# Two of five token tiles gather rows of v and get their expert inputs in a separate pass over u

### What is the reference?

```python
# h: 640 x 1024, after a norm; sub_keys1, sub_keys2: 128 x 128; expert_u, expert_v: 16384 x 1024
qry = (h @ w_pq).reshape(n, 8, 2, 128)                  # 8 heads, two halves
v1, i1 = top_k(qry[:, :, 0] @ sub_keys1.T, 16)
v2, i2 = top_k(qry[:, :, 1] @ sub_keys2.T, 16)
top_s, top_pos = top_k(v1[..., :, None] + v2[..., None, :], 16)      # of 256 sums
idx = take(i1 * 128 + i2, top_pos)                      # 128 experts of each token
gate = softmax(top_s)                                   # per head
act = gelu(einsum('td,tkd->tk', h, expert_u[idx])) * gate
out = einsum('tk,tkd->td', act, expert_v[idx])
x = x + out
```

### What was edited?

The five token tiles are divided: ND = 3 dense tiles and SPARSE = 2 others (TD = 384 and TS = 256 tokens).

- Expert inputs: an early pass over all 128 tiles of u computes z for the 256 sparse tokens only (24 matmuls of 256 columns a tile), with gelu, and stores 128 x 256 values a tile in `g_dram`. A second pass over u computes z for the 384 dense tokens (24 matmuls of 384 columns), two blocks ahead of their outputs. Nothing is read back from `g_dram` for the dense tokens.
- The choice is made for all five token tiles. One-hot matrices, dense gates and `w_dram` exist for the three dense ones only. For the other two, DVE makes lists of row numbers and element numbers.
- Outputs of dense tokens: 6 groups a block in place of 10.
- Outputs of sparse tokens: for each of a token's 128 choices POOL issues two indirect DMAs for 128 tokens at a time, one that fetches the gelu value from `g_dram` (128 elements of 4 bytes) and one that fetches the row of v (128 rows of 4 KB). DVE multiplies values and gates (`coefficients`) and adds each row, scaled by its token's coefficient, to X (`add_row`). That is 256 indirect DMAs of each kind and 256 `add_row`s; a block has 8 of each. Eight rows can be in flight (`vrow`).
- POOL subtracts for 136 tiles of u (all early ones and the first 8 of the second pass), DVE for the other 120.
- Early tiles are LEAD = 40, then three rounds of 24 with one dense token tile's choice each (transposes after tile 14 of a round, a gate batch after each of the next 8), then TAIL = 16. ACT does the exponential of the fourth token tile in the TAIL and that of the fifth after it, and then waits for both lists before it goes on.

The diff, cut to its core:

```diff
+SPARSE = 2
+ND = NT - SPARSE
+TD = ND * P
+TS = SPARSE * P
+NTG = TD // TG
-AHEAD = 20
-NA = AHEAD * EB
-TAIL = 2 * EB
-LEAD = NA - 12 * NT - TAIL
+ROUND = 24
+PICK = 14
+LEAD = 40
+TAIL = NK - ND * ROUND - LEAD
+VSLOTS = 8
...
# PE
+            def expert_tile(k, n, cols, first=False):
                 pe.wait_ge(u_sp, n + 1)
                 if not first:
-                    pe.wait_ge(z_ge, n - 1)
+                    pe.wait_ge(z_ge, n - 3)
+                for kk in range(KT):
+                    for x, (a, b) in enumerate(((0, hhi), (0, hlo), (1, hhi))):
+                        mm = pe.matmul(PS[:, k % 4, 0:cols.stop - cols.start], u16[:, k % 4, a, kk, :], b[:, kk, cols],
+                                       start=(kk == 0 and x == 0), stop=(kk == KT - 1 and x == 2))
...
+            for k in range(TAIL):
+                early_tile(k, NK - TAIL + k)
+            for k in range(2 * EB):
+                z_tile(k, k)
+            pe.wait_ge(wg_ev, CREDIT + TD // 4)
+            with pe.Fori(0, NBLK // 2 - 1) as i:
                 for s in range(2):
+                    y_block(s, i * 2 + s)
                     for k in range(EB):
+                        z_tile(k, i * (2 * EB) + (EB * (s + 2) + k))
             y_block(0, NBLK - 2)
             y_block(1, NBLK - 1)
...
# SP
+            def load_u_again(k, n):
+                sp.wait_ge(u_sp, n + (NK - 3))
+                sp.dma_start(ust[:, k % 4, :, :], u_t[bass.ds(n, 1)].rearrange("e p n -> p (e n)"))\
+                  .then_inc(u_in[k % 4], 16)
...
+            sp.wait_ge(row_s, CREDIT + NK * SPARSE)
+            for t in range(ND, NT):
+                sp.dma_start(y_out[t * P:(t + 1) * P, :], X[:, t, :]).then_inc(y_s, 16)
...
# POOL, after u_low for NBLK + 2 blocks
+            pool.wait_ge(pick_s, SPARSE)
+            for s in range(4):
+                pool.wait_ge(gst[s], 16 * NBLK)
+            def fetch_elements(b):
+                if b >= 2:
+                    pool.wait_ge(coef_s, b - 1)
+                for s in range(EB * b, EB * (b + 1)):
+                    for x in range(SPARSE):
+                        pool.indirect_dma_start(out=coef[:, x, s:s + 1], out_offset=None, in_=g_elem,
+                                                in_offset=bass.IndirectOffsetOnAxis(ap=elem_i[:, x, s:s + 1], axis=0))\
+                            .then_inc(e_in[b % 2], 16)
+            def fetch_rows(b):
+                for s in range(EB * b, EB * (b + 1)):
+                    for x in range(SPARSE):
+                        q = SPARSE * s + x
+                        if q >= VSLOTS:
+                            pool.wait_ge(row_s, CREDIT + q - VSLOTS + 1)
+                        pool.indirect_dma_start(out=vrow[:, q % VSLOTS, :], out_offset=None, in_=v_rows,
+                                                in_offset=bass.IndirectOffsetOnAxis(ap=row_i[:, x, s:s + 1], axis=0))\
+                            .then_inc(r_in[q % VSLOTS], 16)
+            fetch_elements(0)
+            for b in range(NBLK):
+                if b + 1 < NBLK:
+                    fetch_elements(b + 1)
+                fetch_rows(b)
...
# ACT
+            for k in range(TAIL):
+                early_tile(k, NK - TAIL + k)
+                if k == PICK - 4:
+                    shifted_exp(ND)
+            shifted_exp(ND + 1)
+            act.wait_ge(pick_s, SPARSE)
+            zy_steps(0, 0, True)
+            zy_steps(1, 1, True)
...
# DVE
+            def coefficients(par, B):
+                dve.wait_ge(e_in[par], B * (8 * EB * SPARSE) + (16 - 8 * par) * EB * SPARSE)
+                c = coef[:, :, bass.ds(B * EB, EB)]
+                dve.tensor_tensor(c, c, gate[:, :, bass.ds(B * EB, EB)], ALU.mult).then_inc(coef_s, 1)
+            def add_row(B, j):
+                x = j % SPARSE
+                dve.wait_ge(r_in[j], B * 16 + 16)
+                dve.wait_ge(row_s, B * (EB * SPARSE) + (CREDIT + j - 1))
+                dve.scalar_tensor_tensor(out=X[:, ND + x, :], in0=vrow[:, j, :],
+                                         scalar=coef[:, x, bass.ds(B * EB + j // SPARSE, 1)], in1=X[:, ND + x, :],
+                                         op0=ALU.mult, op1=ALU.add).then_inc(row_s, 1)
+            def block_pass(par, B, last=False):
+                for g in range(2 * ND):
+                    if not last and g < EB:
+                        u_low(g, B * EB + (NK + 2 * EB + g))
+                    y_add(par, B, g)
+                    if g == 0:
+                        coefficients(par, B)
+                    add_row(B, g)
+                for k in range(EB):
+                    if not last:
+                        gated_tile(k, par, B + 2)
+                    if k < EB * SPARSE - 2 * ND:
+                        add_row(B, 2 * ND + k)
```

More of the change, by code:

```diff
@@ L41 @@
 OHG = OHB // OHI
-AHEAD = 20
-NA = AHEAD * EB
-TAIL = 2 * EB
-LEAD = NA - 12 * NT - TAIL
+ROUND = 24
+PICK = 14
+LEAD = 40
+TAIL = NK - ND * ROUND - LEAD
+NA = -(-NK * TS // T)
+VSLOTS = 8
 NEG = -3.0e38
@@ L248, in peer_stream_step @@
         oh_s = sem("onehots_ready")
-        gst = [sem(f"gelu_stored{i}") for i in range(2)]
-        g_in = [sem(f"gelu_loaded{i}") for i in range(2)]
+        gst = [sem(f"gelu_stored{i}") for i in range(4)]
+        pick_s = sem("rows_chosen")
+        e_in = [sem(f"chosen_gelu_loaded{i}") for i in range(2)]
+        r_in = [sem(f"chosen_row_loaded{i}") for i in range(VSLOTS)]
+        coef_s = sem("coefficients_ready")
+        row_s = sem("row_added")
         wg_mm = sem("gate_mm_done")
@@ L761, in _ @@
             for k in range(LEAD):
-                z_tile(k, k, k < 2)
-            with pe.Fori(0, NT) as i:
-                for k in range(12):
-                    z_tile(k % 4, i * 12 + (LEAD + k))
-                    if k == 3:
+                early_tile(k, k, k < 4)
+            with pe.Fori(0, ND) as i:
+                for k in range(ROUND):
+                    early_tile(k, i * ROUND + (LEAD + k))
+                    if k == PICK:
                         pe.wait_ge(tk_done, i + 1)
@@ L852, in _ @@
                 load_u(k, EB + k)
-                store_gelu(k, k)
-            for s in range(2):
-                sp.sem_inc(wst_s[s], CREDIT)
-            with sp.Fori(0, NT) as i:
-                for k in range(12):
-                    load_u(k, i * 12 + (LEAD + EB + k))
-                    store_gelu(k, i * 12 + (LEAD + k))
-            for k in range(EB):
-                load_u(k, NA - EB + k)
-            store_gelu(0, NA - 8)
+                if k >= 2:
+                    store_gelu(k - 2, k - 2)
@@ L863, in _ @@
+            with sp.Fori(0, NBLK - 2) as i:
+                for k in range(EB):
+                    load_u(k, i * EB + (2 * EB + k))
+                    store_gelu(k + 2, i * EB + (k + 2))
+            for k in range(EB):
+                load_u_again(k, k)
+                store_gelu(k + 2, NK - EB - 2 + k)
+            for k in range(2):
+                store_gelu(k + 2, NK - 2 + k)
+            for k in range(EB):
+                load_u_again(k, EB + k)
             for s in range(2):
                 sp.wait_ge(wst_s[s], CREDIT + 16 * (NTG // 2))
-                sp.wait_ge(gst[s], 16 * ((NA - TAIL) // 2))
@@ L1302, in _ @@
             for k in range(LEAD):
-                early_tile(k, k, None if k < 2 else 16 * (k // 2))
+                early_tile(k, k, k < 4)
             act.sem_inc(wg_ev, CREDIT)
-            with act.Fori(0, NT) as i:
-                for k in range(12):
-                    early_tile(k, i * 12 + (LEAD + k), i * 96 + (8 * LEAD + 16 * (k // 2)))
-                    if k == 2:
-                        act.wait_ge(tk_exp_in, i + 1)
-                        act.activation(sg, sg, ACT.Exp).then_inc(tk_exp, 1)
-                    if k >= 4:
-                        j = k - 4
+            with act.Fori(0, ND) as i:
+                for k in range(ROUND):
+                    early_tile(k, i * ROUND + (LEAD + k))
+                    if k == PICK - 4:
+                        shifted_exp(i)
+                    if PICK < k <= PICK + 8:
+                        j = k - PICK - 1
                         if j % 2 == 0:
@@ L1831, in zy_pass @@
-            def zy_pass(par, B):
-                for g in range(2 * NT):
-                    if g % 2 == 0 and g < 2 * EB:
-                        u_low(g // 2, B * EB + (2 * EB + g // 2))
-                    y_add(par, B, g)
-                zy_tiles(par, B + 2)
-            for k in range(EB):
-                y_tile(0, 0, k)
-            y_pass(0, 0)
-            with dve.Fori(0, AHEAD // 2 - 1) as i:
-                for s in range(2):
-                    y_pass(1 - s, i * 2 + (1 + s))
@@ L1849, in _ @@
+            dve.sem_inc(y_ev, CREDIT)
+            dve.sem_inc(row_s, CREDIT)
+            for par in range(2):
+                for k in range(EB):
+                    gated_tile(k, par, par)
+            with dve.Fori(0, NBLK // 2 - 1) as i:
```

(5 more changed lines are left out.)

245 lines of the change are left out of this document (102 added, 143 removed).

### Where does the old version spend its time?

The page is one execution under the profiler, slowest core; times in us unless marked ns, Lnnn a source line. Parts: engine busy times, 40 slices in busy tenths (PEclk is TensorE's granted clock), DMA queues, the critical chain, the costliest instruction groups (busy, mean ns, idle before and its releaser), DMA issues.

```text
span 2644.7 us, 40496 instructions
## 1 busy us (share of the span) xinstructions
PE 2495.8 (94%) x15847; PEld 1491.8 (56%) x15847; DVE 1564.7 (59%) x2760; ACT 1048.2 (40%) x1342; POOL 396.3 (15%) x209
## 2 busy tenths in 40 slices
PE   6998679998899999999999899999999999999999
PEld 3445445455466777767767544444445655665564
DVE  5432567464469948888894466666674444444443
ACT  5555335343343456657656422222222232222220
POOL 2442022222221332223222100000000000000000
PEclk9999579999999999999999999999999999999999
DMA  4342064325120337447458654544544232223210
GB/s 169 115 163 80 18 237 166 134 91 192 48 81 9 130 132 227 154 158 240 154 167 251 231 208 174 187 187 170 189 168 159 92 117 109 99 91 135 91 40 40
DMA packets 180580, 370.59 MB, mean 140 GB/s; under 512 B 10801, under 2 KB 92738, under 8 KB 172290
## 3 DMA queue, kind: packets, MB, share of 16 engines
q1 hardware_dynamic: 88946, 278.02, 29.4%
q10 hardware_dynamic: 82240, 41.94, 5.3%
q0 software_dynamic: 9296, 49.29, 5.1%
HBM read 292.28 MB, written 76.68 MB: 140 GB/s over the span
## 4 chain that ended last, share of the span: by engine, by line
PE 78%; DVE 11%; issue 4%; ACT 3%; DMA 3%; POOL 1%; SPq 0%; DVEq 0%; ACTq 0%; POOLq 0%
PE banks L744 31%; PE banks L728 24%; PE banks L352 12%; PE banks L757 2%; PE banks L702 2%; DVE arena L1731 1%; POOL arena L928 1%; DVE arena L1748 1%; DVE arena L1754 1%; DVE arena L1752 1%; ACT arena L1080 1%; DMA arena<-mv_c 1%; DVE arena L1716 1%; DVE arena L1713 1%; DVE arena L1715 1%
## 5 line engine op out<-in xcount | busy, mean ns | idle before, releaser
L728 PE MATMUL banks<-arena 128*128 128x320 f16 x6144 | 855.5, 301 | 9.8 <-POOL arena L1020 5.1
L744 PE MATMUL banks<-arena 128*128 128x512 f16 x3840 | 833.4, 380 | 4.2 <-DVE arena L1822 4.2
L728 PEld LDWEIGHTS banks<-arena 128*128 128x128 f16 x6144 | 604.0, 99 | 249.3 <-issue 10.6
L744 PEld LDWEIGHTS banks<-arena 128*128 128x128 f16 x3840 | 376.2, 98 | 457.2 <-DVE arena L1822 5.0
L1822 DVE TENSOR_TENSOR arena<-arena,banks 128x512 f32<-128x512 f32 x320 | 217.4, 685 | 258.6 <-PE banks L744 258.1
L352 PE MATMUL banks<-arena 128*128 128x512 f16 x1632 | 359.1, 382 | 5.7 <-POOL arena L928 4.1
L352 PEld LDWEIGHTS banks<-arena 128*128 128x128 f16 x1632 | 160.2, 98 | 199.1 <-issue 7.4
L1269 ACT ACTIVATE arena<-arena 128x1024 f16<-128x1024 f32 x128 | 133.7, 1044 | 349.7 <-PE banks L744 349.7
L1020 POOL TENSOR_TENSOR arena<-arena 128x1024 f16<-128x1024 f32 x84 | 187.6, 2234 | 512.8 <-ACT arena L1294 459.6
L1272 ACT ACTIVATE arena<-banks 128x640 f32<-128x640 f32 x128 | 90.0, 703 | 412.6 <-PE banks L728 411.4
L928 POOL TENSOR_TENSOR arena<-arena 128x2048 f16<-128x2048 f32 x40 | 162.8, 4075 | 354.0 <-ACT arena L1036 353.8
(11 more groups left out here) (215 smaller groups left out, 2031.4 us busy)
## 6 DMA issues: line engine op xcount, KB each, us to landing
arena<-u_t SPq DMA_DIRECT2D x128, 512.0 KB, 3.9
arena<-v_t SPq DMA_DIRECT2D x128, 512.0 KB, 4.5
w_dram<-arena ACTq DMA_DIRECT2D x20, 2048.0 KB, 9.7
arena<-w_dram SPq DMA_DIRECT2D x32, 1280.0 KB, 5.5
g_dram<-arena SPq DMA_DIRECT2D x80, 320.0 KB, 2.3
arena<-g_dram SPq DMA_DIRECT2D x80, 320.0 KB, 6.3
arena<-w_in SPq DMA_DIRECT2D x12, 1024.0 KB, 5.0
arena<-bias_p POOLq DMA_DIRECT2D x32, 256.0 KB, 3.1
```

The costliest lines, as they stand in the source:

```text
L728: mm = pe.matmul(PS[:, 2 * (k % 2) + i, 0:320], u16[:, k % 4, a, kk, :], b[:, kk, 320 * i:320 * i + 320], start=(kk == 0 and x == 0), stop ...
L744: mm = pe.matmul(PS[:, bank, :], a16[:, s, a, t * P:(t + 1) * P], v16[:, s, b, half * 512:(half + 1) * 512], start=(e == 0 and x == 0), st ...
```

### What were the times without the change?

| | us |
|---|---|
| median of 3 runs (2646.08 to 2647.04) | 2646.16 |
| the profiled execution, its own time | 2646.49 |
| its span | 2644.7 |
| PE busy | 2495.8 (94%) |
| DVE busy | 1564.7 (59%) |
| ACT busy | 1048.2 (40%) |
| POOL busy | 396.3 (15%) |

### Did it help?

New time over old: 0.9026, so faster.

Measured: **2387.59 us**, median of 4 runs (2387.19 to 2393.84), beside 2646.6 before (4 runs, 2646.08 to 2648.46). The ratio is 0.9026, 95% interval 0.901 to 0.9041: 259 us faster. The profiled execution took 2387.47 us, its span 2385.5.

What follows compares the result with a forecast made beforehand. After 1507 us PE's columns were taken as the bound, before it DVE's choice steps and POOL contention. First output at 1400 + 965.3 + 12 of pauses = 2377, span 2391, 2393 with surroundings; stated 2395 us, range 2370 to 2430.

Steps and rivals of the forecast that it cites:

- The block: Last stage: PE alternates 15.54 us of outputs with 15.60 of z, 31.14 us a block, PE the bound by a hair.
- The sum 965.3: PE from first output to last: 32 x 15.54 + 30 x 15.60 = 965.3 us, before pauses.
- the forecast's 29.0 to 30.2: DVE's back-to-back work in a block: 29.0 us, or 30.2 with `add_row` at 1.3; 93 to 97% of PE's block.
- POOL's price: POOL's indirect DMA issue, taken as 1.2 us; rival at 2.2 us gives 2520, deciding above 1.95; chance 0.16.
- The lock, the rival that ends slower: POOL's issues and DVE's two-input work take turns on shared ports: 41.5 us a block, 2717 us; chance 0.14.
- DMA: Block traffic of 295 GB/s, hidden at 84% share; rival limit of 254 GB/s gives 36.1 us a block, 2549; chance 0.08.
- The lead: Expert work before outputs: start 853.5, rounds of 111.4 us, lists ready 1378, first output 1400 against 1507 before.
- The eight sums: Choice of tiles 1 and 2: eight L1731 each wait for a POOL operation, 20.6 us in place of 5.5.
- The comparisons: DVE's comparisons in each choice: 11.8 us, within a choice of 56 us for tiles 1 and 2.
- The first rows: Start of outputs: 16 element DMAs go first, first `add_row` about 1421, PE stops at its sixth group for 10 us.
- The end: Behind the last group: an addition of 0.69 us, three `add_row`s of 4.3, five stores of 9 with landing of 2.
- The signs: Signs of being right included PE at 100%, POOL issues about 1.2 us, later L1731 near 2.5, DVE 90 to 95%.

Runs made afterwards that it cites:

- e3: The changed kernel with the addition of fetched rows left out, every fetch and wait kept: 2389.76 us, one run.
- e4: The changed kernel with 8 more element DMAs in each block, whose values nobody uses (24 indirect DMAs, not 16): 2597.33 us, one run.
- e5: The changed kernel with each u split of the second pass made twice on DVE: 2507.87 us, one run.
- e9: The changed kernel without the sparse tokens' outputs: no indirect DMAs, coefficients or scaled additions: 2371.63 us, one run.
- e11: The changed kernel with 4 more element DMAs in each block, values unused (20 indirect DMAs): 2418.0 us, one run.
- e6: The changed kernel with 24 early tiles ahead of the first round in place of 40: 2357.79 us, ratio 0.8903.

### Why was the prediction right?

**The block.** Forecast 15.54 and 15.60 in turn at PE 100%; measured to the digit. The sum 965.3 needed every other engine to fit, and e3, e4, e5, e9 and e11 say by how much each does: DVE by 1.0 us of 31.14, POOL by some 6 when pressed, and without the sparse work altogether PE's pace is the same. DVE's real sum, 30.1 us, is the upper end of the forecast's 29.0 to 30.2: an `add_row` costs 1.19 us back to back, not 1.15, and DVE waits 0.59 us for each of ACT's copies. (The forecast's working for that copy, 736 ns less 256 columns at 0.8 ns, gives 0.53; its sum has 0.59, and the wait measures 0.59.) It was PE by a hair, as put.

**POOL's price** was the term with the least support. I took 1.2 us an issue; it is 1.31 and 1.49 busy and 0.30 between, 1.7 us in the crowded state and 1.55 when pressed. It stayed below 1.95, so the error of 0.5 us an issue cost nothing. That was luck as much as judgement, for nothing in the trace before bounded the price from above. Had there been 20 issues a block and not 16, the block would have been longer (e11).

**The lock, the rival that ends slower,** fell, and not for the reason given. The rows show that the issue does wait for DVE's two-input work, which the forecast had held for unlikely, but DVE never waits for the issue. DVE was not stretched, so there is no taking of turns (41.5 us a block), only a longer issue on an engine with room.

**DMA.** Forecast 0.84 and 295 GB/s; measured 0.79 and 306 in the stretch above. The 254 GB/s of the earlier trace rows was a demand and not a limit.

**The lead.** Start 853.5 forecast, 851.9 measured; transposes of tile 0 (L799) 1003 and 998.4; a round 111.4 and 109.1 (the next two L799 at 1107.4 and 1216.6); PE out of work 1345 and 1339.4; lists 1378 and 1369.1; fifth dense tile 1383.5 and 1376.3; first output 1400 and 1394.1. Inside a round one term was far too high and three were too low, and they offset each other. Rows of DVE's timeline:

```profile
887.22 11.16 DVE L1760 TENSOR_TENSOR arena<-arena 128x256 f32<-128x256 f32 x8
...
1056.28 5.48 DVE L1760 TENSOR_TENSOR arena<-arena 128x256 f32<-128x256 f32 x8
...
1088.09 2.29 DVE L1777 TENSOR_TENSOR arena<-arena 128x2048 f16<-128x2048 f16 x1
1090.42 3.04 DVE L1781 TENSOR_TENSOR arena<-arena 128x2048 f16<-128x2048 f16 x1
...
1095.81 3.87 DVE L1777 TENSOR_TENSOR arena<-arena 128x2048 f16<-128x2048 f16 x1
1099.71 3.03 DVE L1781 TENSOR_TENSOR arena<-arena 128x2048 f16<-128x2048 f16 x1
```

The eight sums (L1760, L1731 before) took 5.48 us and not 20.6: in a round one of them waits for POOL, not each. In the first choice (11.16 us) it was four, when POOL rested 0.49 us between subtractions; at 1058.43 it had rested 5.65. The forecast took POOL as busy four fifths of the time throughout, and in the rounds it is busy 50.74 of 100 us (the stretch from 1100 above), while PE waits there for DVE and needs no tile. The comparisons took 17.0 us (1088.09 to 1105.10) and not 11.8, since three of the long ones meet POOL; the ranking took 26.3 and not 23.2, and from the comparisons to the next gate step it was 2.9 and not 0.9. Together a choice of 51.7 us in place of 56.5. The list of waits by tile was wrong; that its sum was near is luck.

**The first rows.** Forecast: first `add_row` at 1421, PE's gap 10 us, from 1413 to 1423. Measured 1415.92, and 11.76 from 1407.24 to 1419.00. The 2 us for PE's first work after a pause were 2.4 after the long gap (96 matmuls in 18.03 us, later 15.60) and 1.6 after the short one. **The end**: 13.5 us behind the last group forecast, 12.6 measured.

**The signs.** Of those that the forecast named for being right, three didn't come though the time did: POOL's issues took more than 1.2 us, L1731 wasn't near 2.5 us in the later tiles but for one of eight, and DVE was busy 87% of the last stage and not 90 to 95%.

What I had not seen is that the lead itself was badly set: e6 shows 30 us that the split of early tiles (LEAD 40) leaves on the table, though the forecast had both signs of it, DVE's wait for the exponential at the front (31.44 us before the change, 51.3 after) and PE's gap at the back.

### What carries over to other kernels?

When work leaves the bound engine, compare every other engine's back-to-back sum with the new block, not its busy share: here 30.1 us on DVE and some 25 on POOL fitted under 31.14, so that PE's saving came through in every block. With 5.0 us more on DVE (e5) a block grew by 4.0, and the stage by 116 us. An order in which an engine idles early and is waited for late (51 and 37 us here) is mended by moving the split, which cost one constant and gave 30 us. A feared contention needs its direction: ask which of the two engines is held, and whether that one has room.

### What did the runs show of the hardware?

- An indirect DMA of 128 rows of 4 KB or of 128 elements costs POOL the same: 0.94 us alone, and 0.30 before the next. So the size of what each of the 128 entries fetches isn't in the price; a list of another length wasn't run. The forecast's nearest row was 1.20 for 2048 runs.
- It mostly waits for a DVE operation that reads two SBUF inputs and then needs 0.8 us more (317 of 465 issues); beside additions from PSUM it doesn't wait (60 of 60). In this kernel that makes 1.31 to 1.49 us in the mean, and up to 3.10 once in a block in e4.
- DVE isn't held by the issue, but it is by POOL's subtraction: L1843 took 2.17, 1.82, 1.94 and 1.82 us beside L1020, 0.56 once POOL had only indirect DMAs. The Trainium skill (SBUF — State Buffer, Who interferes with whom) has the second half: a DVE instruction with two SBUF inputs contends with a GpSimd one that reads SBUF. By its inference descriptor generation would not be held by a tensor-tensor operation. The indirect issues here are: of the 59 that start within an L1835, a tensor-tensor operation, 58 take 1.2 to 2.0 us and not 0.94. So the measurement decides for this form.
- A scaled addition whose scalar lies in memory at an address from a register takes 1.28 us and the next operation starts 1.19 after it, where the split of that size, whose scalar is a constant, takes 1.21 and 1.14 (1913.59 and 1911.85 above). The two also differ in the type of what they write (f32 and f16), and which of the two makes the difference wasn't tested.
